# A decoder trunk on eight cores: weight loads in 2 KB runs, two blocks behind each norm fed with unnormalised inputs, moments by a stationary matrix

## The edit

Three parts. The ring `raw` is laid out in runs of 512 elements (2 KB), so that one row of a chunk lands as two runs instead of one of 4 KB; the chunks and their bytes are the same. The sums of z and of its squares use a stationary 128 x 128 matrix of 1/D with z and its square as one moving operand of 2 x 70 columns, so that each moment lies on every partition and the spreading by TensorE falls away; rstd is then a row of 70 on all partitions, by GpSimd's power. The first two blocks behind each of the first three norms multiply gain times z, with the gain and the offset as two more columns (72 in all), and VectorE corrects their outputs with rstd and mean times rstd; the moments' matmuls stand between the chunks of the first block. The projections ahead of these norms do the first half of their last two chunks before the second half. `whole` returns an empty tuple, so all tiles stay 64 wide.

```diff
-        raw = sb("raw", [P, RING, WIDE])
+        raw = sb("raw", [P, WIDE // RUN, RING, RUN])
...
-                sp.dma_start(raw[:, SLOT[c], 0:WIDTH[c]], src).then_inc(loaded[SLOT[c]], 16)
+
+                sp.dma_start(raw[:, 0:WIDTH[c] // RUN, SLOT[c], :], src.rearrange("p (a n) -> p a n", n=RUN)
+                             ).then_inc(loaded[SLOT[c]], 16)
...
-            pool.memset(ones[:, :], 1.0).then_inc(consts, 1)
-            pool.memset(mean_col, 1.0 / D).then_inc(consts, 1)
-            pool.memset(neg_half, -0.5).then_inc(consts, 1)
+            pool.memset(inv_d[:, :], 1.0 / D).then_inc(consts, 1)
+            pool.memset(neg_half[:, :], -0.5).then_inc(consts, 1)
             for n in range(4):
-                r = T - NORM_FROM[n]
+                at = NORM_FROM[n]
                 pool.wait_ge(eps_ready, n + 1)
-                pool.tensor_tensor(rstd[0:r], var_eps[0:r], neg_half[0:r], ALU.pow).then_inc(rstd_ready, 1)
+                pool.tensor_tensor(rstd[:, at:T], spread[:, at:T], neg_half[:, at:T], ALU.pow).then_inc(rstd_ready, 1)
...
             def norm(n):
-                at = NORM_FROM[n]
-                r = T - at
+                at, c = NORM_FROM[n], COL_LN + n * 2 * DC
+                wide = [P, DC, T - at]
                 if n == 0:
                     dve.wait_ge(own_loaded, 16)
+                    dve.wait_ge(o_done, 1)
+                if n < 3:
+                    dve.tensor_copy(zg[:, :, T:TZ], table[:, c:c + 2 * DC].rearrange("p (a k) -> p k a", a=2))
                 for j in range(2):
                     if j == 0:
                         dve.wait_ge(half_done, n + 1)
@@ -430,26 +456,27 @@
                     dve.scalar_tensor_tensor(z[:, part, at:T], res, ALPHA,
                                              ps[:, ZB + j, 0:4 * T].rearrange("p (a n) -> p a n", n=T)[:, :, at:T],
                                              ALU.mult, ALU.add).then_inc(z_ready, 1)
+                    if n < 3:
+                        dve.wait_ge(z_ready, 2 * n + j + 1)
+                        dve.tensor_tensor(zg[:, part, at:T], z[:, part, at:T],
+                                          table[:, c + 4 * j:c + 4 * j + 4].unsqueeze(2).to_broadcast([P, 4, T - at]),
+                                          ALU.mult).then_inc(zg_ready, 1)
+                moments = ps[:, STAT, 0:2 * T].rearrange("p (a n) -> p a n", n=T)
                 dve.wait_ge(stat_done, n + 1)
-                dve.tensor_copy(moments[0:r], ps[0:r, STAT, 0:2]).then_inc(ln_step, 1)
+                dve.tensor_copy(mean[:, at:T], moments[:, 0, at:T]).then_inc(ln_step, 1)
                 dve.wait_ge(ln_step, 2 * n + 1)
-                dve.scalar_tensor_tensor(neg_var[0:r], mean[0:r], mean[0:r], mean_sq[0:r], ALU.mult,
-                                         ALU.subtract).then_inc(ln_step, 1)
+                dve.scalar_tensor_tensor(spread[:, at:T], mean[:, at:T], -1.0, mean[:, at:T], ALU.mult,
+                                         ALU.mult).then_inc(ln_step, 1)
                 dve.wait_ge(ln_step, 2 * n + 2)
-                dve.tensor_scalar(var_eps[0:r], neg_var[0:r], -1.0, EPS, ALU.mult, ALU.add).then_inc(eps_ready, 1)
+                dve.scalar_tensor_tensor(spread[:, at:T], spread[:, at:T], EPS, moments[:, 1, at:T], ALU.add,
+                                         ALU.add).then_inc(eps_ready, 1)
+                dve.tensor_tensor(z[:, :, at:T], z[:, :, at:T], mean[:, at:T].unsqueeze(1).to_broadcast(wide),
+                                  ALU.subtract).then_inc(centred, 1)
                 dve.wait_ge(rstd_ready, n + 1)
-                dve.tensor_scalar(diag[0:r, 0, 0:r], ident[0:r, 0:r], rstd[0:r], None, ALU.mult).then_inc(diag_ready, 1)
-                dve.tensor_scalar(diag[0:r, 1, 0:r], ident[0:r, 0:r], mean[0:r], rstd[0:r], ALU.mult,
-                                  ALU.mult).then_inc(diag_ready, 1)
-                dve.wait_ge(cast_done, n + 1)
-                wide = [P, DC, r]
-                dve.tensor_tensor(z[:, :, at:T], z[:, :, at:T], ps[:, CAST, 0:r].unsqueeze(1).to_broadcast(wide),
+                dve.wait_ge(centred, n + 1)
+                dve.tensor_tensor(z[:, :, at:T], z[:, :, at:T], rstd[:, at:T].unsqueeze(1).to_broadcast(wide),
                                   ALU.mult).then_inc(scaled, 1)
                 dve.wait_ge(scaled, n + 1)
...
+                dve.scalar_tensor_tensor(mean_rstd[:, at:T], mean[:, at:T], -1.0, rstd[:, at:T], ALU.mult,
+                                         ALU.mult).then_inc(mr_ready, 1)
+
+            def corrected(g):
+
+
+                n, i, at = LAZIES.index(g) // LAZY, LAZIES.index(g), FROM[g]
+                b = i % LAZY
+                dve.wait_ge(chunk_done, BLOCK_DONE[g])
+                dve.tensor_copy(of_lazy[:, b, :, :], banked(g)[:, :, T:TZ])
+                dve.tensor_tensor(u[:, b, :, at:T], banked(g)[:, :, at:T],
+                                  rstd[:, at:T].unsqueeze(1).to_broadcast([P, 4, T - at]), ALU.mult).then_inc(lazy_step, 1)
+                dve.wait_ge(lazy_step, 3 * i + 1)
+                dve.wait_ge(mr_ready, n + 1)
+                for k in range(4):
+                    made = dve.scalar_tensor_tensor(u[:, b, k, at:T], mean_rstd[:, at:T], of_lazy[:, b, k, 0:1],
+                                                    u[:, b, k, at:T], ALU.mult, ALU.add)
+                made.then_inc(lazy_step, 1)
+                dve.wait_ge(lazy_step, 3 * i + 2)
+                dve.tensor_tensor(u[:, b, :, at:T], u[:, b, :, at:T],
+                                  of_lazy[:, b, :, 1:2].to_broadcast([P, 4, T - at]), ALU.add).then_inc(lazy_step, 1)
+                dve.wait_ge(lazy_step, 3 * i + 3)
+                dve.tensor_tensor(u[:, b, :, at:HALO], u[:, b, :, at:HALO],
+                                  halo_mask[:, at:HALO].unsqueeze(1).to_broadcast([P, 4, HALO - at]), ALU.mult
+                                  ).then_inc(u_ready, 1)
...
             def project(n, order, ready):
 
-                at, c0 = NORM_FROM[n], FIRST[PROJ[n]]
-                for i, k in enumerate(order):
+                at, c0, last = NORM_FROM[n], FIRST[PROJ[n]], len(order) - 1
+
+                def half(i, j):
+                    return tiles(ps[:, ZB + j, at:4 * T], T, c0 + i, j * BLOCK, h[:, order[i], at:T], i == 0, i == last,
+                                 whole(c0 + i, j))
+
+                for i in range(last - 1 if n < 3 else last):
                     wait_chunk(c0 + i)
-                    ready(k)
-                    for j in range(2):
-                        made = tiles(ps[:, ZB + j, at:4 * T], c0 + i, j * BLOCK, h[:, k, at:T], i == 0, i == len(order) - 1)
-                        if i == len(order) - 1 and j == 0:
-                            made.then_inc(half_done, 1)
-                    made.then_inc(chunk_done, 1)
-                r = T - at
-                for d in range(DC):
-                    if d % 4 == 0:
-                        pe.wait_ge(sq_ready, 2 * n + d // 4 + 1)
-                    pe.matmul(ps[0:r, STAT, 0:1], z[:, d, at:T], mean_col, start=(d == 0), stop=False)
-                    made = pe.matmul(ps[0:r, STAT, 1:2], sq[:, d, at:T], mean_col, start=False, stop=(d == DC - 1))
-                made.then_inc(stat_done, 1)
-                pe.wait_ge(diag_ready, 2 * n + 2)
-                pe.matmul(ps[:, CAST, 0:r], ones[0:r, :], diag[0:r, 0, 0:r], start=True, stop=True)
-                pe.matmul(ps[:, CAST, T:T + r], ones[0:r, :], diag[0:r, 1, 0:r], start=True, stop=True
-                          ).then_inc(cast_done, 1)
-
-            def blocks(g0, g1):
+                    ready(order[i])
+                    half(i, 0)
+                    half(i, 1).then_inc(chunk_done, 1)
+
+                ends = (last - 1, last) if n < 3 else (last,)
+                for i in ends:
+                    wait_chunk(c0 + i)
+                    ready(order[i])
+                    made = half(i, 0)
+                made.then_inc(half_done, 1)
+                for i in ends:
+                    half(i, 1).then_inc(chunk_done, 1)
+
+            def moments(n, j):
+
+                at = NORM_FROM[n]
+                pe.wait_ge(sq_ready, 2 * n + j + 1)
+                for d in range(4 * j, 4 * j + 4):
+                    made = pe.matmul(ps[:, STAT, 0:2 * T].rearrange("p (a n) -> p a n", n=T)[:, :, at:T], inv_d[:, :],
+                                     zs[:, d, :, at:T], start=(d == 0), stop=(d == DC - 1))
+                if j == 1:
+                    made.then_inc(stat_done, 1)
+
+            def blocks(g0, g1, n=None):
                 for g in range(g0, g1):
                     if g >= BANKS:
                         was = g - BANKS
@@ -661,7 +732,19 @@
                         else:
                             pe.wait_ge(h_ready, FEED[was] + 1)
                     at = FROM[g]
-                    rows(BLOCK_CHUNK[g], ps[:, g % BANKS, at:4 * T], lambda k: x[:, k, at:T])
```

(114 more changed lines are left out.)

4 lines of the change are left out of this document (removed).

## What the kernel has to compute

```python
def reference(x, ...):
    for l in range(DEPTH):          # DEPTH = 2
        if l % 2 == 0:
            m = attn_pool_mixer(x, ...)
        else:
            m = short_conv_mixer(x, ...)
        x = layer_norm(DN_ALPHA * x + m, mix_ln_g[l], mix_ln_b[l])
        f = conv_glu_ffn(x, ...)
        x = layer_norm(DN_ALPHA * x + f, ffn_ln_g[l], ffn_ln_b[l])
    return x

def layer_norm(x, g, b):
    mu = mean(x); var = mean((x - mu) ** 2)
    return (x - mu) * rsqrt(var + LN_EPS) * g + b

def conv_glu_ffn(x, w_up, conv_w, conv_b, w_down):
    gu = causal_dwconv(x @ w_up, conv_w, conv_b)      # three taps
    g, u = split(gu, 2)
    return (silu(g) * u) @ w_down
```

## Baseline

| what | value |
|---|---|
| median time, 2 runs | 386.69 us |
| time of the profiled execution | 389.9 us |
| its span, slowest core (core 6) | 388.3 us |
| spans of the 8 cores | 378.1 to 388.3 us |
| TensorE matmul busy | 299.2 us (77%) |
| TensorE weight load busy | 255.9 us (66%) |
| VectorE busy | 93.0 us (24%) |
| ScalarE busy | 58.6 us (15%) |
| DMA, mean over the span | 264 GB/s, 102.66 MB in 29622 packets |
| instruction queue q8 | 48 packets, 0.79 MB |

### Its profile

The page is one execution under the profiler, slowest core; times in us unless marked ns, Lnnn a source line. Parts: engine busy times, 40 slices in busy tenths (PEclk is TensorE's granted clock), DMA queues, the critical chain, the costliest instruction groups (busy, mean ns, idle before and its releaser), DMA issues.

```text
span 388.3 us, 13202 instructions; the slowest of 8 cores (378.1 to 388.3 us)
## 1 busy us (share of the span) xinstructions
PE 299.2 (77%) x6160; PEld 255.9 (66%) x6160; DVE 93.0 (24%) x342; ACT 58.6 (15%) x168; POOL 3.6 (1%) x14
## 2 busy tenths in 40 slices
PE   4999999975677777696748668787768778699991
PEld 1445744465677667686747568677768667699991
DVE  0031545400323322423000132200133132314003
ACT  1001223310013311222000001200002211222001
POOL 1000000000000000000000000000000000000000
PEclk9999999997668988988999668877758878778885
DMA  7999999999839999999999729999939999920001
GB/s 217 307 340 345 318 324 333 342 333 312 279 87 300 318 333 324 343 327 312 327 327 332 268 58 296 329 339 333 338 106 264 316 338 335 344 91 6 3 3 27
DMA packets 29622, 102.66 MB, mean 264 GB/s; under 512 B 4352, under 2 KB 4480, under 8 KB 29568
## 3 DMA queue, kind: packets, MB, share of 16 engines
q1 hardware_dynamic: 29568, 101.82, 79.8%
HBM read 101.55 MB, written 0.26 MB: 262 GB/s over the span
## 4 chain that ended last, share of the span: by engine, by line
PE 56%; issue 37%; DVE 3%; DMA 1%; ACT 1%; POOL 0%; POOLq 0%; SPq 0%; ACTq 0%; DVEq 0%
PE ps L522 35%; PE ps L544 8%; PE ps L590 7%; PE ps L645 1%; PE ps L564 1%; DMA raw<-stream 1%; PE ps L646 1%; DVE x L454 1%; PE ps L575 1%; PE ps L626 1%; DVE kt L446 1%; DVE kt L449 1%; PE ps L649 1%; POOL small L250 0%; DVE kt L430 0%
## 5 line engine op out<-in xcount | busy, mean ns | idle before, releaser
L522 PE MATMUL ps<-x,raw 128*64 128x66 f32 (+2 forms) x3584 | 139.3, 251 | 47.8 <-issue 36.6
L522 PEld LDWEIGHTS ps<-x,raw 128*64 128x64 f32 x3584 | 135.9, 164 | 51.3 <-issue 39.5
L522 PE MATMUL ps<-h,raw 128*64 128x68 f32 (+3 forms) x1920 | 69.1, 240 | 19.6 <-issue 19.6
L522 PEld LDWEIGHTS ps<-h,raw 128*64 128x64 f32 x1920 | 67.4, 154 | 21.0 <-issue 21.0
L311 ACT ACTIVATE v<-ps,table 128x68 f32<-128x68 f32 (+1 forms) x88 | 28.6, 406 | 125.7 <-PE ps L522 125.7
L468 DVE SCALAR_TENSOR_TENSOR v<-ps,table,v 128x68 f32<-128x68 f32 (+1 forms) x88 | 19.1, 279 | 103.9 <-ACT v L311 103.9
L544 PE MATMUL ps<-xt,raw 128*128 128x512 f32 x64 | 30.6, 643 | 5.4 <-DMA raw<-stream 5.4
L590 PE MATMUL ps<-raw,xt 128*128 128x512 f32 x64 | 28.4, 596 | 0.0
L544 PEld LDWEIGHTS ps<-xt,raw 128*128 128x128 f32 x64 | 13.2, 208 | 22.0 <-issue 22.0
L590 PEld LDWEIGHTS ps<-raw,xt 128*128 128x128 f32 x64 | 11.8, 190 | 13.5 <-issue 13.4
L473 DVE SCALAR_TENSOR_TENSOR v<-ps,table,v 128x68 f32<-128x68 f32 (+1 forms) x88 | 19.1, 280 | 0.8
(11 more groups left out here) (69 smaller groups left out, 99.7 us busy)
## 6 DMA issues: line engine op xcount, KB each, us to landing
raw<-stream SPq DMA_DIRECT2D x187, 512.0 KB, 8.4
xt<-stream SPq DMA_DIRECT2D x3, 512.0 KB, 9.2
xt<-stream SPq DMA_DIRECT2D x2, 256.0 KB, 3.8
raw<-stream SPq DMA_DIRECT2D x2, 256.0 KB, 4.7
own<-own_in SPq DMA_DIRECT2D x1, 344.0 KB, 12.6
wpool<-wpool_in SPq DMA_DIRECT2D x1, 256.0 KB, 17.4
out<-x SPq DMA_DIRECT2D x2, 128.0 KB, 2.1
table<-table_in SPq DMA_DIRECT2D x1, 228.0 KB, 17.4
```

The costliest lines, as they stand in the source:

```text
L522: made = pe.matmul(dst[half:half + HALF, j * T:j * T + n] if n <= T else dst[half:half + HALF, j * TU:j * TU + n], raw[:, SLOT[c], at + j ...
```

## Expected

The prediction took the weight stream, 101.8 MB at 325 GB/s, as a lower bound of some 325 us with its start. Its terms summed as 386.7 - 22 - 1 + 8 - 8 = 364 us, range 350 to 379.

## On the chip

The edit cost 3.6% of the run time.

The changed kernel takes 403.06 us (median of 11 runs, 400.67 to 405.09) against 389.46 us (10 runs, 385.96 to 391.67) before: a ratio of 1.0365 with a 95% interval of 1.0317 to 1.0412. It is slower by 3.7%. The chip runs some executions in a slower state; ratios and intervals here leave these out, while medians hold all executions, so that a ratio can differ a little from the quotient of two medians. The profiled execution took 405.22 us, its slowest core 403.6 us.

A forecast was written before the change was run, and what follows sets the result against it.

The forecast's parts named there:

- The norms hold TensorE for 31 us and two early blocks turn that into 9: minus 22: At the first three norms: early blocks start from gain times z, so the norms cost 9 us instead of 31.
- The last norm loses its spreading but gets a wider power: minus 1: At the last norm: the spreading falls away, the power gets wider, together minus 1 us.
- The moments' matmuls take 2 to 2.5 us a norm: At the norms: 16 added records of up to 140 columns, 2 us a norm, 2.5 at a lower clock.
- VectorE has room for the corrections: At the early blocks: VectorE, 24% busy, has room to correct their outputs; no time given.
- DMA that no longer idles brings new pauses: plus 8: At and behind three norms: DMA no longer idles, the unbroken 11.5 us gets a pause or more, plus 8 us.
- Shorter runs let instruction loads in sooner: minus 8: At TensorE's pauses, taken as instruction loads queued behind weight packets: minus 8 us, half of a hoped 16.

## Looking back

### Why the prediction was wrong

The forecast was 364 us (350 to 379); measured were 403.06 us. The main cause is GpSimd's power on full width. The step that failed is the price of this power: the forecast named "a wider power" only in the last norm, inside a minus of 1 us, and had no term for it in the other three, where it let the two early blocks hide the whole norm. The power is worth plus 31 to 34 us: with the power left out and constants in its place the kernel took 371.75 us, with the power kept and the same constants 406.16 us, and with square root and reciprocal on the other engines and true values 371.42 us. One power on 128 x 70 took 11.97 us and on 128 x 64 10.90 us, so some 0.17 us a column, while the kernel before raised one column in 0.55 us. Taking 0.55 us for each column from that old record would have given 38 us and been far too much, but it would have shown that 70 columns cannot be taken as one; the forecast took its price from no row.

Point by point:

- *The norms hold TensorE for 31 us and two early blocks turn that into 9: minus 22.* The mechanism is right once the power is away: with constants in place of the power TensorE waited nowhere for VectorE, where 11.2 and 7.3 us of its waits named VectorE in the kernel before. As built, the stop only moved: TensorE went on for two blocks and then waited 6.6, 10.5 and 9.1 us for x.
- *The last norm loses its spreading but gets a wider power: minus 1.* Wrong. From its first residual sum to the issue of the first store, the last norm took 9.1 us before and 17.3 us in the changed kernel, plus 8; with square root and reciprocal it took 7.0 us. So the loss of the spreading was worth 2 us, and the power took it back and 8 more.
- *The moments' matmuls take 2 to 2.5 us a norm.* Right: two groups of 8 records took 1.12 us each at the second norm and 1.3 us each at the third.
- *VectorE has room for the corrections.* Right: its busy time rose from 93.0 to 106.5 us, and with the power out of the way none of TensorE's waits names VectorE.
- *DMA that no longer idles brings new pauses: plus 8.* This loss was not seen. With constants in place of the power and 4 KB runs, thus everything but the two costs, the kernel took 363.88 us, 26 us less than before, where this forecast without its run length would have had minus 15 (minus 22, minus 1, plus 8). TensorE's pauses for nothing shown summed to 56.1 us before and 56.7 us in that kernel; with 2 KB runs to 61.0 us in the old kernel and 82.0 us with constants. Longer pauses did not make the gain smaller: it was 26 us in the first pair (390.1 to 363.9) and 27 us in the second (398.3 to 371.8). Between norms the pace is that of the weight queues: from 125 to 215 us they moved 327 GB/s in the kernel before at a clock of 0.91, and 328 GB/s with constants and 4 KB runs at 0.83. So neither the pauses nor the clock were terms of their own there. How TensorE is held to the pace of the queues was not isolated. It does not seem short of weights: a chunk landed 8.4 us after its issue in the median of the kernel before, while a lap of the 34 slots takes some 55 us, an estimate from 512 KB a chunk at 325 GB/s.
- *Shorter runs let instruction loads in sooner: minus 8.* Wrong in sign: the 2 KB runs cost 5 to 10 us. Put alone into the kernel before, they made it 398.31 us (ratio 1.0235, 1.0165 to 1.0305), plus 8; taken out of the kernel with constants, they gave 7.9 us back by the medians and some 10 by the ratios, and taken out of the changed kernel 5. The weight queue's packets took 322 to 325 us of the 16 engines with them and 310 to 313 without, for the same bytes. No run shows instruction loads getting in sooner: the instruction queue's 48 packets were busy for 0.9% of the span against 0.8%, how long they had waited the profile does not show, and TensorE's pauses grew. That the pauses are instruction loads is still only argued: they come about every 128 matmul records, the 12320 records of TensorE in the kernel before (6160 matmuls and 6160 weight loads) make 257 for each of the 48 packets, and the pauses end when the weights have all landed.

Taken in this order the steps add up: minus 26 for the early blocks, the moments and what comes with them, plus 8 for the runs, plus 31 for the power, together plus 13; measured plus 13.6. The sizes hold for this order only, since the runs cost 5 us in the changed kernel and 8 to 10 without the wide power. Nor is each term pure. In the last stretch, where TensorE is busy throughout, a matmul record took 33.3 ns in the kernel before and 33.4 in the changed one, at a granted clock of 0.81, and 29.3 with constants and 4 KB runs and 28.9 with square root and reciprocal, at 1.00. For the some 1000 records behind the last weights that is an estimate of 4 us of clock, inside the minus 26 and inside the plus 31.

The Trainium skill bears on two of these. "GPSIMD Engine Reference", section "Elementwise — side-by-side cycle accounting", gives some 2.6 cycles an element for a sum of two operands on GpSimd. It has 4497 ns for 2048 elements a partition, 2.2 ns each. The multiply and add of one operand that stood in for the power here took 0.24 to 0.68 us for 64 to 70 columns with its start, where the Trainium skill's figure gives an estimate of 0.14 to 0.15 us for the elements alone; that does not speak against it. The power took 0.17 us a column, some 80 times the Trainium skill's figure for a sum, so that an operation's place among elementwise ones says nothing of its price. The Trainium skill's "Perfetto Trace Analysis", section "DMA Optimizations", says that batching small transfers into larger ones, from 2 KB to 4 KB for example, can dramatically improve throughput, above all when a kernel is bound by DMA. This case agrees in sign, with 315 against 327 GB/s from 125 to 215 us in the old kernel with either run length, but that is a gain of 4% and no dramatic one.

### What to carry to other kernels

Before a function on an engine is widened, find its record in the trace and ask what it costs per column: a record of one column (0.55 us here) is no price for 70 columns (11.97 us). Work put in front of a chain hides it only as long as this work lasts; at the second norm 4.2 us of early blocks were left when a power of 11.6 us began, and the last norm has none. When several parts are changed at once, run each alone on the old kernel: a layout that looks neutral in bytes cost 2% here, on queues that were already full.

### What the runs showed that was not expected

The granted clock rose when the kernel got faster. In the last stretch, with all weights landed and TensorE busy throughout, the windows of the changed kernel and of the one with square root and reciprocal read (us, busy us by engine (instructions), granted clock, DMA share, GB/s):

```profile
360.00:384.00 24.00, 23.65 (x709) 23.50 (x705) 2.95 (x12) 2.19 (x7) 0.00 (x0) 0.81 0.02 4
```

```profile
335.00:358.00 23.00, 23.00 (x796) 23.00 (x792) 4.60 (x22) 3.29 (x11) 0.00 (x0) 1.00 0.02 5
```

0.81 of full speed in the one, and 1.00, the 2.4 GHz level, in the other. There all eight cores read 1.00 in this window, while in the kernel before four of the eight read 0.78 to 0.81 from 345 to 376 us. The mean over the span was 0.837 to 0.905 after and 0.917 to 0.962 with square root and reciprocal. The values do not explain it: with the power kept and constants in x it was 0.84 to 0.90. What goes with it are the stops of TensorE: the kernels with cores at 0.81 there stood for 7 to 11 us at each of three norms, the kernel before among them, and those with constants or with square root and reciprocal did not. Whether a stop itself lowers the clock later was not tested. TensorE's busy time was 294.5 us with the power and 278.2 us with square root and reciprocal. How much of the 31 to 34 us came by way of the clock was not separated beyond the estimate of 4 us for the last stretch. Most of the difference arises earlier: the last weights had landed at about 350 us in the changed kernel and at about 330 us with square root and reciprocal, and behind that point the last norm was 10 us longer.

The rate of the queues answered to the run length more finely than expected. From 125 to 215 us, divided by the busy share of the queues, it was 308 to 319 GB/s on every core of the five kernels with 2 KB runs, and 322 to 333 on every core of the three with 4 KB runs.
